# A hybrid encoder on one core: scores ahead of the latents' transposes, and the work between them shared out anew

## Chip, core and metric

One Trainium2 chip, one of its cores. The metric is the device time of one execution in microseconds (us), the median of several runs. All data are float32. Five engines run their own instruction streams and wait for one another through semaphores: TensorE (PE; its weight loads are PEld), VectorE (DVE), ScalarE (ACT), GpSimd (POOL) and SyncE (SP), which issues most of the transfers.

## The reference

Two layers over 512 tokens of width 1024. The part that matters here is the first half of a layer, up to attention:

```python
z = h @ w_in                                   # 512 x 3488; the first 1440 columns here
q_a, k_a, v_a, q_lat, kv_lat, k_rope, gate_a, gate_b = split(z)
qa = apply_rope(rms_norm(q_a), cos_a, sin_a)   # 8 heads of 64
ka = apply_rope(rms_norm(k_a), cos_a, sin_a)   # 2 heads of 64
y_a = gqa_attention(qa, ka, v_a) @ w_proj_a    # softmax(q k^T / 8) v
qb = rms_norm(q_lat, q_a_norm) @ w_q_b         # q_lat: 384 columns
kv = rms_norm(kv_lat, kv_norm) @ w_kv_b        # kv_lat: 256 columns
k_r = apply_rope(k_rope, cos_b, sin_b)         # 32 columns, shared by all heads
y_b = mla_attention(qb.., kv.., k_r)
```

Behind it come the gates, the output projection, a mixture of 16 experts and, after both layers, a final norm.

## The kernel before

Tokens lie in four tiles of 128 on the partitions. The input projection (line 1811) goes into `z` (1440 columns a tile), which ScalarE copies out of PSUM. VectorE norms and rotates queries and keys, four tiles one after the other (`qk_s`), while the projection of the latents still runs. ScalarE squares the latents behind each copy; when all four tiles are done, VectorE adds the epsilon (lines 1278 and 1279), ScalarE takes roots (1007), and VectorE scales the latents in eight instructions (1284, 1285; `lat_s`), then rotates the shared key and copies it to `kr` (1287 to 1292).

Everything is needed with columns on the partitions. `transposes(g, ...)` makes four 128x128 transposes on TensorE into bank `g % 2`, waits first that group `g - 2` has been read (`tr_e`), and counts `tr_r`. Groups TR_QK to TR_QK + 4 are the queries (four) and keys (one), TR_LAT to TR_LAT + 4 the latents (three of q_lat, two of kv_lat). All ten are evacuated by ScalarE in `evac` (line 953), the latents with the norm's gain as scale. TensorE makes all ten before its first scores; TR_KR is the count at which all have been read.

Attention then runs in steps k over 16 "pairs" (units u): one query tile, and two heads h that lie on 64 rows each. In step k TensorE makes the scores of u = k (line 1925, banks 4 to 7), the values' product of u = k - 3 (line 1935, bank 1) and the transposes of the probabilities of u = k - 1 (line 1945, banks 2 and 3). VectorE takes row maxima (line 1337), reciprocals of sums (1329) and scales the probabilities (1331). ScalarE takes exponentials with sums (1025) and copies transposed probabilities to `probT` (1033). Two sets of buffers alternate by u % 2. In the first attention, odd steps also hold parts of the modulation's product (`mod_part`); `mod_part(0)`, a product with a vector of ones into bank 0 (line 1829), runs in step 1.

The buffers of `reg_b` are shared in time: `z` fills it, and `probT` and the bias row `mod_q` lie over its third and fourth tile. GpSimd waits for the last latent's transposes before it loads the bias row (line 836), and `mod_rows(0)` on VectorE wants that row in step 8. The order on each engine is the program's; nothing reorders it.

```python
pe.wait_ge(lat_s, l * 2 + 1)
for c in range(5):
    at = Z_QL + c * P
    transposes(TR_LAT + c, [z[:, t, at:at + P] for t in range(NT)])
pe.wait_ge(tr_e, l * TR + TR_KR)
```

## Time and profile before

| | us |
|---|---|
| median of 3 runs | 1547.74 (1547.1 to 1547.87) |
| the profiled execution | 1547.94 |
| its span, first to last instruction | 1546.0 |
| TensorE busy | 1461.4 (95%) |
| VectorE busy | 615.0 (40%) |
| ScalarE busy | 427.2 (28%) |
| GpSimd busy | 87.1 (6%) |
| mean granted clock of TensorE | 0.982 of full speed |

Times in the rows below are microseconds from the start of the span, and means are nanoseconds. A count such as x8 merges instructions of a kind that follow each other; rows of one engine may overlap, since it starts one instruction while the last one drains. In brackets stands how long the engine had been idle and which instruction released it.

### The profile page before, as it was taken

How to read it: one execution, taken by the hardware profiler on the slowest of the kernel's cores; microseconds unless marked ns; L12 is line 12 of the kernel's file. 1: busy time of each engine (PE TensorE's matmuls, PEld its weight loads, DVE VectorE, ACT ScalarE, POOL GpSimd, SP SyncE). 2: the span in 40 equal slices, each digit the busy share in tenths (PEclk: the TensorE clock that was granted, in tenths of full speed). 3: DMA queues.
4: the chain of work that ended last, by engine and by line, in shares of the span. 5: the costliest groups of instructions: out<-in, count | busy, mean ns of one | idle time of the engine just before them, and what ended most of it. 6: DMA issues, size and time to landing. Idle time of an engine off the chain costs nothing.

```text
span 1546.0 us, 19921 instructions
## 1 busy us (share of the span) xinstructions
PE 1461.4 (95%) x7688; PEld 797.8 (52%) x7689; DVE 615.0 (40%) x1395; ACT 427.2 (28%) x988; POOL 87.1 (6%) x96
## 2 busy tenths in 40 slices
PE   4998999999999799999899899999999969999997
PEld 1565555677754443343346555666776433333333
DVE  0377554565742511111165774464333251111115
ACT  1427565300011211111141565541000122111112
POOL 0000002000000101100000000110000010111000
PEclk8999999999999799999999999999999979999999
DMA  9626073225282799999972703401303368999994
GB/s 361 243 84 247 2 247 107 83 67 151 65 316 97 287 372 392 421 419 422 375 272 109 243 35 122 151 1 41 109 1 152 148 231 340 407 408 420 424 413 188
DMA packets 94874, 346.80 MB, mean 224 GB/s; under 512 B 13738, under 2 KB 37898, under 8 KB 80376
## 3 DMA queue, kind: packets, MB, share of 16 engines
q1 hardware_dynamic: 69152, 305.68, 50.8%
q0 software_dynamic: 8976, 31.40, 5.5%
q10 hardware_dynamic: 16648, 8.40, 1.9%
q8 instruction: 63, 1.03, 0.3%
q14 instruction: 35, 0.29, 0.1%
HBM read 331.55 MB, written 21.00 MB: 228 GB/s over the span
## 4 chain that ended last, share of the span: by engine, by line
PE 87%; DMA 6%; DVE 3%; ACT 2%; issue 1%; DVEq 0%; SPq 0%; POOLq 0%; ACTq 0%
PE bank L2130 18%; PE bank L1868 13%; PE bank L1811 10%; PE bank L2141 9%; PE bank L2036 7%; PE bank L1910 7%; PE bank L1925 5%; PE bank L1935 4%; PE bank L1945 4%; DMA ring<-in_w 3%; PE bank L1851 2%; PE bank L1775 2%; DMA ring<-in_w_ada 1%; PE bank L1740 1%; PE bank L2096 1%
## 5 line engine op out<-in xcount | busy, mean ns | idle before, releaser
L2130 PE MATMUL bank<-ring,reg_b 128*32 128x512 f32 (+2 forms) x1312 | 269.0, 602 | 2.1 <-ACT reg_b L1113 2.1
L1811 PE MATMUL bank<-ring,hT 128*128 128x512 f32 (+3 forms) x512 | 158.9, 471 | 2.4 <-ACT hT L946 2.4
L2130 PEld LDWEIGHTS bank<-ring,reg_b 128*32 128x32 f32 (+2 forms) x1312 | 86.4, 125 | 139.7 <-issue 136.9
L2141 PE MATMUL bank<-ring,reg_b 128*32 128x512 f32 (+2 forms) x768 | 141.5, 594 | 6.8 <-DMA ring<-in_w 5.4
L1811 PEld LDWEIGHTS bank<-ring,hT 128*128 128x128 f32 x512 | 97.7, 192 | 59.0 <-issue 32.2
L1910 PE MATMUL bank<-reg_a,ring 128*128 128x512 f32 x256 | 112.6, 593 | 0.9 <-issue 0.9
L2036 PE MATMUL bank<-ring,reg_b 128*128 128x512 f32 x256 | 113.0, 596 | 0.0
L1113 ACT ACTIVATE reg_b<-bank,cur 128x128 f32<-128x128 f32 x176 | 64.0, 470 | 164.9 <-PE bank L2096 164.9
L1025 ACT ACTIVATE reg_f<-bank,nmax 128x512 f32<-128x512 f32 x128 | 87.2, 684 | 57.2 <-DVE nmax L1337 56.1
L1337 DVE TENSOR_REDUCE nmax<-bank 128x1 f32<-128x512 f32 x128 | 83.7, 685 | 47.9 <-PE bank L1925 47.7
L2141 PEld LDWEIGHTS bank<-ring,reg_b 128*32 128x32 f32 (+2 forms) x768 | 47.6, 123 | 78.7 <-issue 76.1
L1868 PE MATMUL bank<-hT,ring 128*128 128x256 f32 x384 | 88.1, 379 | 0.0
L1637 DVE TENSOR_TENSOR reg_d<-bank,reg_c 128x512 f32<-128x512 f32 x44 | 30.3, 691 | 138.5 <-PE bank L2141 138.5
L2130 PE MATMUL bank<-hT,reg_b 128*32 128x512 f32 (+2 forms) x288 | 84.6, 593 | 0.0
L1868 PEld LDWEIGHTS bank<-hT,ring 128*128 128x128 f32 x384 | 72.8, 190 | 15.8 <-issue 6.7
L1945 PE MATMUL bank<-cst,reg_f 128*128 128x128 f32 x512 | 71.8, 282 | 7.9 <-DVE reg_f L1331 5.1
L1625 DVE TENSOR_TENSOR reg_b<-bank,reg_b 128x512 f32<-128x512 f32 x22 | 15.2, 692 | 159.0 <-ACT reg_b L1120 159.0
L1910 PEld LDWEIGHTS bank<-reg_a,ring 128*128 128x128 f32 x256 | 48.5, 190 | 55.6 <-issue 54.9
L2036 PEld LDWEIGHTS bank<-ring,reg_b 128*128 128x128 f32 x256 | 47.7, 190 | 56.3 <-issue 56.3
L1331 DVE TENSOR_SCALAR reg_f<-reg_f,linv 128x512 f32<-128x512 f32 x128 | 66.2, 517 | 10.3 <-issue 0.4
L1945 PEld LDWEIGHTS bank<-cst,reg_f 128*128 128x128 f32 x512 | 55.4, 142 | 28.1 <-DVE reg_f L1331 18.8
L1630 DVE TENSOR_TENSOR reg_b<-bank,reg_b 128x512 f32<-128x512 f32 x22 | 15.2, 692 | 123.6 <-PE bank L2130 123.6
(305 smaller groups left out, 1832.8 us busy)
## 6 DMA issues: line engine op xcount, KB each, us to landing
ring<-in_w SPq DMA_DIRECT2D x72, 2048.0 KB, 15.4
ring<-in_w_ada SPq DMA_DIRECT2D x19, 2048.0 KB, 11.8
reg_a<-in_w SPq DMA_DIRECT2D x12, 2048.0 KB, 12.7
hT<-in_w SPq DMA_DIRECT2D x12, 2048.0 KB, 15.6
ring<-in_w_in SPq DMA_DIRECT2D x10, 2048.0 KB, 19.3
vb<-in_w_ada ACTq DMA_DIRECT2D x16, 512.0 KB, 3.9
ring<-in_w_o SPq DMA_DIRECT2D x4, 2048.0 KB, 8.1
ring<-in_w_proj_a SPq DMA_DIRECT2D x8, 512.0 KB, 10.7
```

Of the source, the lines that this page charges most:

```text
L1025: A(prob[:, u % 2, h, :], bank[4 + at][:, :], ACT.Exp, bias=nmax[:, at:at + 1], accum_out=lsum[:, at:at + 1]).then_inc(ex_s, 1)
L1113: ins = A(xsT[:, b, cc, :], bank[(p0 + k) % 2][:, c * P:(c + 1) * P], ACT.Identity, scale=scale2(cc), bias=shift2(cc))
L1331: TS(prob[:, u % 2, h, :], prob[:, u % 2, h, :], linv[:, at:at + 1], None, ALU.mult).then_inc(pn_s, 1)
L1337: v.tensor_reduce(nmax[:, at:at + 1], bank[4 + at][:, :], X, ALU.max, negate=True).then_inc(mx_s, 1)
L1811: ins = pe.matmul(bank[z_bank(k)][:, 0:n], hT[:, c, t * P:(t + 1) * P], w[:, c, :], start=c == 0, stop=c == NC - 1)
L1868: ins = pe.matmul(bank[bk][:, half * 256:(half + 1) * 256], w[:, c, :], tokens[:, c, :], start=c == 0, stop=c == 3)
L1910: ins = pe.matmul(branch_bank(j, q)[:, :], w[:, c, (j % 4) * P:(j % 4 + 1) * P], oT[:, c + 4 * q, :], start=c == 0, stop=c == 3)
L1925: pe.matmul(bank[4 + 2 * (u % 2) + h][:, :], q_of(k, h), k_of(k, h), start=True, stop=True).then_inc(s_r, 1)
L1945: ins = pe.transpose(bank[2 + h][:, kc * P:(kc + 1) * P], prob[:, u % 2, h, kc * P:(kc + 1) * P], ident)
L2036: ins = pe.matmul(wo_bank(k)[:, :], mT[:, c, t * P:(t + 1) * P], w[:, c, :], start=c == 0, stop=c == NC - 1)
L2130: ins = pe.matmul(bank[bk][at:at + n, :], xsT[:, p % 2, c, at:at + n], slot(MOE_SLOT[j, m], NC, F)[:, c, :], start=c == 0, stop=c == NC - 1)
L2141: ins = pe.matmul(bank[6 + h][at:at + n, :], uT[:, c, at:at + n], slot(MOE_SLOT[j, 2], 4, D)[:, c, h * 512:(h + 1) * 512], start=c == 0, s ...
```

## The change

Scores of the first pair come right behind the transposes of queries and keys. The latents' five transposes move into the first three steps of attention: two in step 0, one in step 1, two in step 2. VectorE copies query groups 0 and 1 out of PSUM and evacuates latents 1 and 3; ScalarE keeps query groups 2 and 3, the keys, and latents 0, 2 and 4. Since `tr_e` is one count, each evacuation waits for its turn. The shared key's rotation goes to GpSimd in six operations, written straight to `kr`, with a semaphore of its own (`kr_s`), for which ScalarE waits ahead of latent 0. `mod_part(0)` moves from step 1 to step 3, since it shares bank 0 with the transposes. In step 1 VectorE takes the maxima of pair 1 ahead of the scaling of pair 0. The two buffers of `probT` change places.

```diff
--- before.py
+++ after.py
@@ -298,8 +298,8 @@
         tok_w = ring[:, 5, 0:3072].rearrange("p (k c n) -> p k c n", k=3, c=4)
         sum_w = [r.rearrange("p (c n) -> p c n", c=4) for r in (ring[:, 5, 3584:4096], reg_d[:, 2048:2560], reg_b[:, 5120:5632])]
         part = ring[:, 5, 3072:3584].rearrange("p (k n) -> p k n", k=2)
-        probT_a = (pairT(reg_b[:, 4096:5120]), pairT(vb[:, :, :].rearrange("p t n -> p (t n)")))
-        probT_b = (probT_a[0], pairT(reg_c[:, 2048:3072]))
+        probT_a = (pairT(vb[:, :, :].rearrange("p t n -> p (t n)")), pairT(reg_b[:, 4096:5120]))
+        probT_b = (probT_a[1], pairT(reg_c[:, 2048:3072]))
         zsq = reg_f[:, 0:1280].rearrange("p (b n) -> p b n", b=2)
         rot = reg_f[:, 1280:1920].rearrange("p (b n) -> p b n", b=2)
         rot_b = reg_f[:, 0:512].rearrange("p (b n) -> p b n", b=2)
@@ -440,7 +440,8 @@
         zms_s = sem("z_mean_squares")
         zrt_s = sem("z_roots")
         qk_s = sem("heads_rotated")
-        lat_s = sem("latents_normed_then_rotated_key")
+        lat_s = sem("latents_normed")
+        kr_s = sem("shared_key_steps_of_rotation")
         gl_s = sem("layer_gains_loaded")
         s_r = sem("scores_ready")
         mx_s = sem("row_max")
@@ -830,6 +831,17 @@
                 if l < DEPTH - 1:
                     pool.dma_start(bias_c[:, :, :], b_ada[l + 1, 0:2 * D].rearrange("(m p c) -> p m c", m=2, c=NC)).then_inc(nb_s, 16)
 
+                wait(pool, z_e, l * 16 + 16)
+                k1, k2 = z[:, :, Z_KR:Z_KR + 16], z[:, :, Z_KR + 16:Z_KR + RD]
+                pool.tensor_tensor(kr[:, :, 0:16], k1, cos_b, ALU.mult)
+                pool.tensor_tensor(kr[:, :, 16:RD], k2, cos_b, ALU.mult).then_inc(kr_s, 1)
+                wait(pool, kr_s, l * 3 + 1)
+                pool.tensor_tensor(k1, k1, sin_b, ALU.mult)
+                pool.tensor_tensor(k2, k2, sin_b, ALU.mult).then_inc(kr_s, 1)
+                wait(pool, kr_s, l * 3 + 2)
+                pool.tensor_tensor(kr[:, :, 0:16], kr[:, :, 0:16], k2, ALU.subtract)
+                pool.tensor_tensor(kr[:, :, 16:RD], kr[:, :, 16:RD], k1, ALU.add).then_inc(kr_s, 1)
+
                 for g in range(2):
                     if g == 0:
                         wait(pool, tr_r, l * TR + (TR_LAT + 5))
@@ -1005,16 +1017,23 @@
                             A(reg_f[:, QL:QL + KVL], z[:, t, Z_KVL:Z_KVL + KVL], ACT.Square, accum_out=stz[:, t, 11:12]).then_inc(zl_s, 1)
                 act.wait_ge(zms_s, l * 2 + 2)
                 A(stz[:, :, 10:12], stz[:, :, 10:12], ACT.Sqrt).then_inc(zrt_s, 1)
-                for j in range(4):
+                act.wait_ge(tr_e, l * TR + (TR_QK + 2))
+                for j in range(2, 4):
                     evac(l, TR_QK + j, qaT[:, j, :])
                 evac(l, TR_QK + 4, kaT)
                 act.wait_ge(gl_s, l * 64 + 64)
-                for c in range(5):
+                act.wait_ge(kr_s, l * 3 + 3)
+
+                def latent(c):
+
+                    act.wait_ge(tr_e, l * TR + (TR_LAT + c))
                     evac(l, TR_LAT + c, (qlT[:, c, :] if c < 3 else kvlT[:, c - 3, :]), scale=gain_l[:, c:c + 1])
 
                 def attend(u0, n, probT):
 
                     for k in range(n + 1):
+                        if u0 == 0 and k < 2:
+                            latent(2 * k)
                         if k < n:
                             u = u0 + k
                             for h in range(2):
@@ -1024,6 +1043,8 @@
                                     act.wait_ge(pt_r, (l * UNITS + u - 2) * 2 + (h + 1))
                                 A(prob[:, u % 2, h, :], bank[4 + at][:, :], ACT.Exp, bias=nmax[:, at:at + 1],
                                   accum_out=lsum[:, at:at + 1]).then_inc(ex_s, 1)
+                        if u0 == 0 and k == 2:
+                            latent(4)
                         if k >= 1:
                             u = u0 + k - 1
                             for h in range(2):
@@ -1274,6 +1295,9 @@
                     rotate(heads[:, :, 0:32], heads[:, :, 32:64],
                            cos_a[:, t:t + 1, :].broadcast_to([P, QK_HEADS, 32]),
                            sin_a[:, t:t + 1, :].broadcast_to([P, QK_HEADS, 32]), rr[0], rr[1]).then_inc(qk_s, 1)
+                for j in range(2):
+                    v.wait_ge(tr_r, l * TR + (TR_QK + j + 1))
+                    v.tensor_copy(qaT[:, j, :], bank[(TR_QK + j) % 2][:, :]).then_inc(tr_e, 1)
                 v.wait_ge(zl_s, l * NT + NT)
                 TS(stz[:, :, 10:11], stz[:, :, 10:11], 1.0 / QL, EPS, ALU.mult, ALU.add)
                 TS(stz[:, :, 11:12], stz[:, :, 11:12], 1.0 / KVL, EPS, ALU.mult, ALU.add).then_inc(zms_s, 1)
@@ -1284,12 +1308,12 @@
                     TS(z[:, t, Z_QL:Z_QL + QL], z[:, t, Z_QL:Z_QL + QL], stz[:, t, 10:11], None, ALU.mult)
                     ins = TS(z[:, t, Z_KVL:Z_KVL + KVL], z[:, t, Z_KVL:Z_KVL + KVL], stz[:, t, 11:12], None, ALU.mult)
                 ins.then_inc(lat_s, 1)
-                krv = z[:, :, Z_KR:Z_KR + RD]
-                rk2 = [rot[:, k, 0:64].rearrange("p (t n) -> p t n", t=NT) for k in range(2)]
-                rotate(krv[:, :, 0:16], krv[:, :, 16:32], cos_b, sin_b, rk2[0], rk2[1])
-                v.drain()
-                v.tensor_copy(kr[:, :, :], krv).then_inc(lat_s, 1)
-                v.drain()
+
+                def latent(c):
+
+                    v.wait_ge(tr_e, l * TR + (TR_LAT + c))
+                    v.wait_ge(tr_r, l * TR + (TR_LAT + c + 1))
+                    TS(qlT[:, c, :] if c < 3 else kvlT[:, c - 3, :], bank[(TR_LAT + c) % 2][:, :], gain_l[:, c:c + 1], None, ALU.mult).then_inc(tr_e, 1)
 
                 def mod_rows(g):
 
@@ -1320,21 +1344,27 @@
 
                 def attend(u0, n, pairs):
 
+                    def norm(u):
+                        for h in range(2):
+                            at = 2 * (u % 2) + h
+                            v.wait_ge(ex_s, (l * UNITS + u) * 2 + (h + 1))
+                            v.reciprocal(linv[:, at:at + 1], lsum[:, at:at + 1])
+                            v.drain()
+                            TS(prob[:, u % 2, h, :], prob[:, u % 2, h, :], linv[:, at:at + 1], None, ALU.mult).then_inc(pn_s, 1)
+
                     for k in range(n + 3):
-                        if 1 <= k < n + 1:
-                            u = u0 + k - 1
-                            for h in range(2):
-                                at = 2 * (u % 2) + h
-                                v.wait_ge(ex_s, (l * UNITS + u) * 2 + (h + 1))
-                                v.reciprocal(linv[:, at:at + 1], lsum[:, at:at + 1])
-                                v.drain()
-                                TS(prob[:, u % 2, h, :], prob[:, u % 2, h, :], linv[:, at:at + 1], None, ALU.mult).then_inc(pn_s, 1)
+                        if 1 < k < n + 1:
+                            norm(u0 + k - 1)
                         if k < n:
                             u = u0 + k
                             for h in range(2):
                                 at = 2 * (u % 2) + h
                                 v.wait_ge(s_r, (l * UNITS + u) * 2 + (h + 1))
                                 v.tensor_reduce(nmax[:, at:at + 1], bank[4 + at][:, :], X, ALU.max, negate=True).then_inc(mx_s, 1)
+                        if k == 1:
+                            norm(u0)
+                        if u0 == 0 and k in (0, 2):
+                            latent(k + 1)
                         if k >= 3:
                             u = u0 + k - 3
                             c, t = pairs[k - 3]
@@ -1815,11 +1845,13 @@
                 for j in range(4):
                     transposes(TR_QK + j, [z[:, t, j * P:(j + 1) * P] for t in range(NT)])
                 transposes(TR_QK + 4, [z[:, t, 512:640] for t in range(NT)])
-                pe.wait_ge(lat_s, l * 2 + 1)
-                for c in range(5):
+                def latent_transposes(c):
+
+                    if c == 0:
+                        pe.wait_ge(lat_s, l + 1)
                     at = Z_QL + c * P
                     transposes(TR_LAT + c, [z[:, t, at:at + P] for t in range(NT)])
-                pe.wait_ge(tr_e, l * TR + TR_KR)
+                pe.wait_ge(tr_e, l * TR + TR_LAT)
 
                 def mod_part(i):
 
@@ -1923,7 +1955,13 @@
                                 pe.wait_ge(ex_s, (l * UNITS + u - 1) * 2)
                             for h in range(2):
                                 pe.matmul(bank[4 + 2 * (u % 2) + h][:, :], q_of(k, h), k_of(k, h), start=True, stop=True).then_inc(s_r, 1)
-                        if k < n and u0 == 0 and k % 2 == 1:
+                        if u0 == 0 and k < 3:
+                            for c in ((0, 1), (2,), (3, 4))[k]:
+                                latent_transposes(c)
+                        if u0 == 0 and k == 3:
+                            pe.wait_ge(tr_e, l * TR + TR_KR)
+                            mod_part(0)
+                        if 3 < k < n and u0 == 0 and k % 2 == 1:
                             mod_part(k // 2)
                         if k >= 3:
                             u = u0 + k - 3
@@ -1961,7 +1999,7 @@
                         if hf == 0 and g == NT:
 
                             pe.wait_ge(mr_s, l * 2 + 2)
-                            pe.wait_ge(lat_s, l * 2 + 2)
+                            pe.wait_ge(kr_s, l * 3 + 3)
                             for t in range(NT):
                                 ins = pe.transpose(bank[0][0:RD, t * P:(t + 1) * P], kr[:, t, :], ident)
                                 if t % 2:
```

## Rows read from the trace of the kernel before

**Rows 1.** The page: the chain that ended last, share of the span by engine.

```profile
PE 87%; DMA 6%; DVE 3%; ACT 2%; issue 1%; DVEq 0%; SPq 0%; POOLq 0%; ACTq 0%
```

**Rows 2.** Table by stretch, both layers: length, busy time (instructions), granted clock, DMA share, GB/s.

```profile
117.49:138.40 20.91, 16.50 (x105) 9.94 (x103) 12.72 (x39) 15.75 (x34) 0.62 (x1) 0.92 0.99 364
138.40:181.90 43.50, 43.50 (x393) 24.51 (x392) 32.83 (x86) 30.31 (x76) 1.31 (x2) 1.00 0.12 46
866.43:886.58 20.15, 15.12 (x104) 8.78 (x103) 12.71 (x39) 15.65 (x34) 0.63 (x1) 1.00 0.99 362
...
122.00:125.00 3.00, 3.00 (x14) 2.22 (x13) 1.48 (x9) 1.96 (x3) 0.00 (x0) 0.51 1.01 429
```

**Rows 3.** Chain of waits, layer 0, start, length: input projection; one steady step of attention.

```profile
94.87 22.63 PE bank L1811 x86
...
135.36 1.06 PE bank L1925 x4
136.42 1.02 PE bank L1935 x16
137.44 1.02 PE bank L1945 x8
```

**Rows 4.** Timeline, layer 0: start, length, engine, line, operation, tiles, count [idle before <-releaser].

```profile
117.32 1.04 PE L1775 MATMUL bank<-cst,reg_b 128*128 128x128 f32 x8
...
119.01 0.17 DVE L1278 TENSOR_SCALAR stz<-stz 128x4 f32<-128x4 f32 x1 [2.24 <-ACT reg_f L1005]
...
119.40 1.06 ACT L953 ACTIVATE reg_c<-bank 128x512 f32<-128x512 f32 x2
...
119.81 0.42 DVE L1284 TENSOR_SCALAR reg_b<-reg_b,stz 128x384 f32<-128x384 f32 x1
...
121.92 0.35 DVE L1285 TENSOR_SCALAR reg_b<-reg_b,stz 128x256 f32<-128x256 f32 x1
...
126.00 0.66 PE L1775 MATMUL bank<-cst,reg_b 128*128 128x128 f32 x4 [0.28 <-ACT reg_d L953]
...
127.40 1.28 ACT L1025 ACT_TABLE_LOAD   x1
...
127.44 1.99 PE L1925 MATMUL bank<-reg_c 64*128 64x512 f32 x8 [0.78 <-ACT reg_d L953]
...
128.60 1.29 DVE L1337 TENSOR_REDUCE nmax<-bank 128x1 f32<-128x512 f32 x2 [4.90 <-PE bank L1925]
129.32 0.69 ACT L1025 ACTIVATE reg_f<-bank,nmax 128x512 f32<-128x512 f32 x1 [0.64 <-DVE nmax L1337]
...
129.35 1.04 PE L1829 MATMUL bank<-reg_a,ones 128*1 128x512 f32 x8
...
130.13 0.16 DVE L1329 RECIPROCAL linv<-lsum 128x1 f32<-128x1 f32 x1 [0.25 <-ACT reg_f L1025]
...
130.92 1.32 PE L1945 MATMUL bank<-cst,reg_f 128*128 128x128 f32 x8 [0.52 <-DVE reg_f L1331]
...
138.40 1.13 PE L1925 MATMUL bank<-reg_c 64*128 64x512 f32 x4
```

**Rows 5.** Timeline, layer 1: the scores of the fifth step.

```profile
886.58 1.13 PE L1925 MATMUL bank<-reg_c 64*128 64x512 f32 x4
```

**Rows 6.** Groups by form, VectorE: its one copy of 128x512 out of PSUM.

```profile
L1435 DVE COPY hT<-bank 128x512 f32<-128x512 f32 x2 | 1.4, 692 | 1.1 <-PE bank L1775 1.1
```

**Rows 7.** Groups by form, GpSimd: its nearest operation.

```profile
L846 POOL TENSOR_TENSOR ring<-hT 128x1024 f32<-128x1024 f32 x2 | 4.7, 2350 | 112.3 <-PE bank L1861 112.3
```

**Rows 8.** Timeline, GpSimd beside VectorE, layer 0, second half of latent attention.

```profile
256.69 2.54 POOL L849 TENSOR_TENSOR ring<-hT,ring 128x1024 f32<-128x1024 f32 x1 [0.18 <-POOL hT L847]
...
257.40 2.12 DVE L1331 TENSOR_SCALAR reg_f<-reg_f,linv 128x512 f32<-128x512 f32 x1
```

**Rows 9.** Timeline, ScalarE: a table load and the next activation.

```profile
502.73 1.28 ACT L1101 ACT_TABLE_LOAD   x1
504.21 0.26 ACT L1101 ACTIVATE reg_f<-reg_d 128x64 f32<-128x64 f32 x1 [0.20 <-DVE reg_d L1413]
```

## Prediction

> **What bounds the kernel now.** I read the page's chain first: TensorE is 87% of what ended last [rows 1], so only idle time of TensorE can be won. The chain in order of time then showed where it stops being TensorE's own: between the last matmul of the input projection and the steady steps of attention. That matmul ends at 117.49 us in layer 0 (94.87 + 22.63) [rows 3]; in layer 1 the chain leaves it at 866.43, where the stretch of layer 1 begins. A steady step is scores 1.06, values 1.02 and transposes 1.02 us, without a gap [rows 3]. From the fifth step's scores, at 138.40, TensorE is busy for 43.50 of 43.50 us [rows 2]. So I measure both kernels by one mark: how long after the projection the scores of pair 4 start. It is 20.91 us in layer 0 and 20.15 in layer 1 [rows 2]. Per layer the mark holds 40 transposes (5.1 us by the steady step's rate, 1.02 for eight), four scores (4.2), three groups of probability transposes and one of values (4.1), and the one-row product of 1.0 [rows 3, 4]. That is 14.4 us of work, and the 5.7 to 6.5 us that remain a layer are the most that any order could return.
>
> The difference between the layers, 0.76 us, is the clock: layer 0 ran at 0.51 of full speed, the 1.2 GHz level, from 122 to 125 us, and its stretch has 0.92 against 1.00 in layer 1 [rows 2]. TensorE had waited for ScalarE's copies just before that fall, as it did in layer 1 without one; so I don't count on its return, nor on its absence.
>
> In the timeline the order is plain [rows 4]. The first eight transposes are issued at 117.32. Their copies wait on ScalarE, which is still squaring latents until 119.0, and start at 119.40. Then all ten groups pass through two banks and one copying engine; the first scores start at 127.44, though queries and keys were ready long before.
>
> **The change, step by step.** All times here count from the end of the projection.
>
> 1. *Copies of queries and keys.* VectorE copies groups 0 and 1 out of PSUM. Its copy of that size took 0.69 us [rows 6]; two in a row of its PSUM reads took 1.29 [rows 4]. Four transposes took 0.66 us (126.00), and a reader follows within 0.04, so a group can be copied 0.69 after it starts [rows 4]. So: group 0 ready 0.52, copies end 1.21 and 1.82; groups 2 and 3 ready 1.94 and 2.55. The epsilon step of the latents, now behind these copies, starts at 1.82 instead of 1.52 (119.01). ScalarE's first copy follows that step by 0.39 (119.40 after 119.01): 2.21. It ends 2.80, the next 3.30; group 4 is ready 3.53, copied 4.14. Scores of pair 0 start at 4.18, where they started at 9.95.
>
> 2. *Scaling of the latents.* It follows the epsilon step by 0.80 and takes 2.46 with its last instruction (119.81 to 122.27) [rows 4]: 2.62 to 5.08. The rotation of the shared key leaves VectorE, so the row maxima of pair 0 start as soon as they can, 1.16 after the scores (127.44 to 128.60): 5.34, both done 6.63.
>
> 3. *Latents 0 and 1* follow scores 0 on TensorE: 5.24, ready 5.93 and 6.44. ScalarE evacuates latent 0 from 5.93 to 6.62, VectorE latent 1 from 6.65 to 7.34. Scores 1 fill TensorE from 6.27 to 7.33, latent 2 to 7.85.
>
> 4. *The table load.* It sat under the first scores and maxima (127.40 to 128.68, the exponential at 129.32) and cost nothing [rows 4]. Now it stands behind latent 0 and takes 1.28 on the path: 6.63 to 7.91. This is the largest loss inside the change, 1.3 us against an exponential that could start with its maximum at 6.05. Exponentials of pair 0 start 7.93. VectorE's reciprocal follows by 0.81, TensorE's transposes by another 0.79 (129.32, 130.13, 130.92): 9.53 for head 0 and, by the spacing of the reciprocals, 10.22 for head 1. Moving maxima 1 ahead of this normalisation is free: they run 7.43 to 8.72 and the exponential is done at 8.74.
>
> 5. *From 10.22 on TensorE is full.* Head 1's transposes 0.51, scores 2 1.06, latents 3 and 4 1.03, transposes 1 1.02, scores 3 1.06, the one-row product 0.95 to 1.04 (its eight records [rows 4]), values 0 1.02, transposes 2 1.02: 7.7 in all. In between, latent 2 goes before exponential 1 on ScalarE (9.38 to 10.07; exponentials to 11.52), so the normalisation of pair 1 is ready at about 12.3 and its transposes need it at 12.8. Latent 4 follows exponential 2 and ends at 15.1; the one-row product, which shares bank 0 and now waits for it, could start at 14.9. That is 0.2 of idle. Scores 4 start at 18.15.
>
> The gains are 20.91 - 18.15 = 2.8 in layer 0 and 20.15 - 18.15 = 2.0 in layer 1 [rows 2, 5], together 4.8. Behind the mark everything keeps its order, so the probability tiles' swap costs nothing (were a write to wait for its buffer, it would be one copy's half microsecond): each pair still alternates between two buffers, and pair 1's write over the old projection comes behind its transposes, which follow all latents. The bias row that GpSimd loads now waits until 12.8 (was 9.2) and is wanted at pair 8, over ten us later; the cover is ample.
>
> 6. *GpSimd's rotation.* Six operations of 64 elements with two handshakes. ScalarE waits for them before latent 0, at 5.93; behind that wait on its queue are the table load and all exponentials. They can start at about 0.5, when the projection's last copy is out. No such short one is in the trace: the nearest, 1024 elements, takes 2.35 us [rows 7], which by elements alone is 0.15 for 64; I take 0.25 (VectorE needs 0.22 for it in the kernel before) and so an end at 2.4. At 0.15 it ends at 1.8. With the row's whole 2.35 each, the upper bound, it would end at 15 and cost 9 a layer. Nothing is lost up to 0.8 each, if VectorE is not disturbed.
>
> But GpSimd can hold VectorE up: the scaling at 257.40 took 2.12 us, where such a one takes 0.49, and ended with GpSimd's operation of 256.69 to 259.23 [rows 8]. The scalings at 2.62 to 5.08 are of this kind. In the Trainium skill, "SBUF — State Buffer", section "Who interferes with whom", GpSimd and such VectorE instructions take one port pair in turn, whole instructions at a time. By that rule, the trace agrees: 1.63 us were lost to one operation. By my 0.25 the rotation is over before the scalings begin, so the sum keeps only 0.1 a layer for it.
>
> On the table load the notes and the trace part. The Trainium skill, "ScalarE: Activation LUTs", section "What ACT_TABLE_LOAD costs", adds a drain of about 1.38 us to the load; were that so, the sum would be about 2.8 us worse, 1545.8. The next activation came 0.20 after another load, and was then waiting for VectorE [rows 9]; so the row bounds any such tail at 0.20, and the sum takes none.
>
> Sum: 4.8 less 0.2 for the port is 4.6. The profiled execution took 1547.94 around its span of 1546.0, 0.20 above the median of 1547.74; the same difference off the median gives 1543.1.
>
> **Rivals.**
> - *The shared port or a slow GpSimd.* At 0.5 us each the rotation ends near 3.9, two operations stand against the scalings, and latent 0 is about 0.9 later in each layer: a gain of 2.8, 1544.9. For it speaks row 257.40; against it the shortness of the operations. 0.14.
> - *The end is on the other side:* the same place, but each operation long. Latent 0 comes later by what the rotation takes beyond 0.8 each, and from 1.2 to 1.3 each the gain is gone. At 1.5 it ends at 9.9, 4.0 later than ScalarE wants it: layer 0 loses 1.2, layer 1 2.0, 1551.0. Against it: the proportion of elements. 0.05.
> - *A tail behind the table load.* At the row's bound of 0.20 it costs 0.4, 1543.5, inside the forecast's range. Should this load hold the exponential back as long again as its own 1.28, 2.6 are lost, 1545.7; against it stands the 0.20 [rows 9]. 0.04. The Trainium skill's drain, named above, would come to about this.
> - *Given back later.* The expert stages and the layer's start load heavily, and a load that doesn't shift would keep its old time; half the gain lost is 1545.4. Against it: every load waits for work behind attention, none for a fixed time. 0.08.
> - *Clock.* If TensorE falls to the lower level again in this stretch in one layer, up to 0.8 is lost there; if layer 0 no longer does, that is in the sum already. Inside the forecast's own range.
> - *More than this:* if copies and handshakes overlap better, the path to 10.22 shortens; bounded by the idle time above. 0.07 for under 1541.6.
>
> **Numbers.** The forecast with its clock and handshakes, 1541.6 to 1544.5, has 0.62. The range takes the partial gains in: 1541.5 to 1546.0 leaves out 0.07 below and about 0.12 above. A change under 0.2%, 3.1 us, is what a measurement of this kernel can't tell from none. Faster than 1544.6 then has 0.73 (forecast, more, and part of the port's case), within it 0.21, slower 0.06.
>
> **What would show it.** Scores 0 about 4.2 us after the projection; scores 4 about 18.2 in both layers; the table load straight behind latent 0 with the exponential at its end; six GpSimd rows of about 0.25 us ended before VectorE's scalings; no TensorE gap over 0.3 behind pair 0's transposes but the one before the one-row product. The prediction is wrong if those GpSimd rows are near 1 us, if a scaling is stretched, or if the mark moves and the span doesn't follow.

## The result and the profile after

The changed kernel takes 1553.61 us, the median of 7 runs (1551.16 to 1556.82), beside 1547.74 (1547.10 to 1550.81) for the kernel before on the same chip. The ratio is 1.0032, with an interval of 1.0019 to 1.0045: slower by 0.3%, where 1543.1 was forecast. The profiled execution is the longest of the seven, 1556.82 with a span of 1555.1, so its trace holds about 9 us more than the one of before, where the medians differ by 5.9.

The chain of the page has hardly moved (TensorE was 87%) [rows 1]:

```profile
PE 89%; DMA 5%; DVE 3%; ACT 2%; issue 1%; SPq 1%; DVEq 0%; POOLq 0%; ACTq 0%
```

The table by stretch (length, busy time and instructions of PE, PEld, DVE, ACT and POOL, granted clock, DMA share, GB/s). The first two lines are the marks, from the end of the input projection to the fifth step's scores, in layers 0 and 1; the next four run from the first to the fourth scores of a half of the latent attention, two halves in each layer:

```profile
117.35:135.11 17.76, 14.86 (x105) 8.77 (x103) 14.91 (x39) 14.30 (x34) 2.64 (x7) 1.00 0.99 350
870.38:889.84 19.46, 16.43 (x104) 9.42 (x103) 15.11 (x39) 14.30 (x34) 2.66 (x7) 0.91 0.99 356
201.96:210.70 8.74, 7.32 (x31) 3.83 (x29) 6.36 (x14) 5.88 (x14) 0.00 (x0) 1.00 1.04 389
251.31:264.18 12.87, 9.03 (x30) 4.68 (x29) 8.81 (x15) 5.88 (x14) 8.42 (x6) 0.87 0.46 163
956.69:965.43 8.74, 7.32 (x31) 3.83 (x29) 6.36 (x14) 5.88 (x14) 0.00 (x0) 1.00 1.04 386
1006.04:1020.16 14.12, 10.28 (x30) 5.60 (x29) 9.38 (x16) 6.61 (x17) 7.40 (x4) 0.78 0.01 2
259.50:262.50 3.00, 3.00 (x7) 1.77 (x8) 1.32 (x4) 0.60 (x1) 0.59 (x2) 0.50 0.98 350
881.00:884.00 3.00, 3.00 (x10) 1.17 (x9) 1.49 (x5) 1.72 (x5) 0.00 (x0) 0.50 1.01 369
```

Three of the same halves of the kernel before, which the prediction had not read as stretches (the other first half was 7.85 too):

```profile
205.25:213.10 7.85, 7.36 (x31) 3.73 (x30) 5.94 (x14) 4.96 (x13) 0.00 (x0) 1.00 1.04 387
253.71:263.23 9.52, 7.41 (x30) 3.73 (x29) 7.60 (x14) 4.77 (x12) 8.71 (x6) 1.00 0.22 76
...
1001.89:1012.53 10.64, 8.81 (x31) 4.73 (x29) 8.41 (x15) 5.81 (x15) 7.69 (x4) 0.84 0.01 2
```

The marks are where the change was meant to act. They fell from 20.91 to 17.76 us and from 20.15 to 19.46 [rows 2, 5]: 3.8 us were won. In layer 1 the clock ate most of it: 881 to 884 us ran at 0.50, the 1.2 GHz level, and TensorE was busy for 16.43 us there against 14.86 in layer 0. Run 10 below has the same opening at the full clock in both layers, 17.75 and 17.89; there the change is worth 2.4 and 2.3 us a layer, against 20.15 before.

But all four halves of the latent attention, which no part of the change was thought to touch, are longer: 7.85 to 8.74, 9.52 to 12.87, 7.85 to 8.74, 10.64 to 14.12. That is 8.6 us, more than twice the gain. The timeline of VectorE and TensorE at the start of such a half shows why (start, length, engine, line, operation, tiles, count, idle time before and its releaser). After:

```profile
203.02 0.69 DVE L1363 TENSOR_REDUCE nmax<-bank 128x1 f32<-128x512 f32 x1 [7.67 <-PE bank L1957]
...
205.59 0.69 DVE L1363 TENSOR_REDUCE nmax<-bank 128x1 f32<-128x512 f32 x1 [0.17 <-PE bank L1957]
206.20 0.15 DVE L1351 RECIPROCAL linv<-lsum 128x1 f32<-128x1 f32 x1
```

```profile
206.98 1.29 PE L1983 MATMUL bank<-cst,reg_f 128*128 128x128 f32 x8 [1.42 <-DVE reg_f L1353]
```

Before:

```profile
206.31 0.69 DVE L1337 TENSOR_REDUCE nmax<-bank 128x1 f32<-128x512 f32 x1 [7.67 <-PE bank L1925]
207.16 0.69 DVE L1337 TENSOR_REDUCE nmax<-bank 128x1 f32<-128x512 f32 x1 [0.17 <-PE bank L1925]
207.84 0.16 DVE L1329 RECIPROCAL linv<-lsum 128x1 f32<-128x1 f32 x1
```

```profile
208.68 0.60 PE L1945 MATMUL bank<-cst,reg_f 128*128 128x128 f32 x4
```

Before, the normalisation of the first pair stood behind two maxima (207.84); now it stands behind four (206.20). TensorE's transposes come 5.02 us after the first scores (201.96 to 206.98), where it was 3.43 (205.25 to 208.68), and TensorE is idle for 1.42 of that. The two maxima in between have to wait for the second pair's scores (VectorE idle for 0.17 before the last of them), so the first normalisation now waits for these scores too. VectorE's `attend` is one helper for the attention that opens the layer and for both latent halves; the exchange of maxima and normalisation at its second step (`1 < k` and `if k == 1: norm(u0)`) has no condition on `u0`, so it acts in all three. In the second halves it meets GpSimd's differences for the token blocks:

```profile
254.21 2.34 POOL L861 TENSOR_TENSOR ring<-hT,ring 128x1024 f32<-128x1024 f32 x1 [0.18 <-POOL hT L859]
...
255.79 1.05 DVE L1353 TENSOR_SCALAR reg_f<-reg_f,linv 128x512 f32<-128x512 f32 x1
...
256.73 2.34 POOL L863 TENSOR_TENSOR ring<-hT,ring 128x1024 f32<-128x1024 f32 x1 [0.18 <-POOL ring L861]
...
256.89 0.66 PE L1983 MATMUL bank<-cst,reg_f 128*128 128x128 f32 x4 [1.98 <-DVE reg_f L1353]
256.98 2.37 DVE L1353 TENSOR_SCALAR reg_f<-reg_f,linv 128x512 f32<-128x512 f32 x1
...
259.41 1.07 PE L1983 MATMUL bank<-cst,reg_f 128*128 128x128 f32 x4 [1.86 <-DVE reg_f L1353]
```

Two scalings in a row take 1.05 and 2.37 us in place of 0.49, each ending within 0.3 us of the end of a GpSimd operation; TensorE stands idle for 1.98 and then 1.86 us, and from 259.5 it runs at 0.50. Before, one was held up for over a microsecond [rows 8].

The opening itself ran nearly as forecast. Layer 0, timeline:

```profile
117.82 1.29 DVE L1300 COPY reg_c<-bank 128x512 f32<-128x512 f32 x2 [1.38 <-PE bank L1805]
...
118.06 0.31 POOL L836 TENSOR_TENSOR kr<-reg_b,cst 128x64 f32<-128x64 f32 x1 [75.19 <-ACT reg_b L1008]
...
119.90 0.52 POOL L843 TENSOR_TENSOR kr<-kr,reg_b 128x64 f32<-128x64 f32 x1
...
121.39 1.13 PE L1957 MATMUL bank<-reg_c 64*128 64x512 f32 x4 [0.69 <-ACT reg_c L965]
...
122.00 0.34 DVE L1309 TENSOR_SCALAR reg_b<-reg_b,stz 128x256 f32<-128x256 f32 x1
...
123.22 0.69 ACT L965 ACTIVATE reg_d<-bank,gain_l 128x512 f32<-128x512 f32 x1 [1.89 <-PE bank L1805]
...
123.93 1.28 ACT L1044 ACT_TABLE_LOAD   x1
...
125.22 0.69 ACT L1044 ACTIVATE reg_f<-bank,nmax 128x512 f32<-128x512 f32 x1
...
126.81 1.00 PE L1983 MATMUL bank<-cst,reg_f 128*128 128x128 f32 x5 [1.63 <-DVE reg_f L1353]
```

These answer to [rows 4, 6, 7, 9]: copies on VectorE 1.29 for two, the first GpSimd step of the rotation 0.31 and the last 0.52, beside a scaling, scores 0 at 121.39, latent 0 at 123.22, the table load behind it, the exponential at its end, the transposes at 126.81.

### The profile page after: what moved, and what is told of

Read it like the earlier page. It is cut to its first block, busy times and chain, and to the rows that moved or that the text cites. A ratio compares the mean times of both kernels' runs of the same rounds, so it can differ in the third digit from the quotient of the medians.

```text
span 1555.1 us, 19931 instructions
## 1 busy us (share of the span) xinstructions
PE 1469.2 (94%) x7688; PEld 800.4 (51%) x7689; DVE 620.2 (40%) x1389; ACT 424.1 (27%) x980; POOL 90.5 (6%) x108
## 4 chain that ended last, share of the span: by engine, by line
PE 89%; DMA 5%; DVE 3%; ACT 2%; issue 1%; SPq 1%; DVEq 0%; POOLq 0%; ACTq 0%
PE bank L2168 18%; PE bank L1900 12%; PE bank L1841 10%; PE bank L2179 10%; PE bank L2074 7%; PE bank L1942 7%; PE bank L1957 6%; PE bank L1983 4%; PE bank L1973 4%; DMA ring<-in_w 3%; PE bank L1883 2%; PE bank L1805 2%; PE bank L2134 1%; PE bank L1770 1%; PE bank L1893 1%; PE bank L1888 1%
```

## The experiments

The theory after the first look at the trace: the exchange, through the shared helper, costs 0.9 us in each latent half, and in the second halves it also costs a collision with GpSimd. The rivals: GpSimd's rotation or the new split of the work costs the time, or the gain is simply given back in the expert stages. All runs below are of whole kernels; the kernel before was timed beside each call, at 1548.3, 1548.1, 1548.3 and 1548.2 us. "Marks" are those of layers 0 and 1.

**1. The exchange only in the opening attention.** The rest of the change stays.

```diff
-                        if 1 < k < n + 1:
+                        if (1 if u0 else 2) <= k < n + 1:
                             norm(u0 + k - 1)
...
-                        if k == 1:
+                        if k == 1 and u0 == 0:
                             norm(u0)
```

> The changed kernel, but VectorE takes the maxima of the second pair ahead of the scaling of the first only in the first attention; in both halves of the latent attention the old order stands. Theory O (order): the helper is shared, and in the latent attention, where a pair's scores take 1.73 us and not 1.06, the scaling of the first pair waits for scores that are late; the changed kernel's trace loses 0.9 us in each first half and 2.6 to 3.5 in each second half by it, about 8 us in two layers. Theory O expects 1543 to 1546 us, the median of the changed kernel less 8 to 9. Theory C (clock): the time went into more stretches at the lower clock level (ten in the changed kernel's trace against seven), which come from the new order around the first attention; then this kernel stays within 1.5 us of the changed kernel's 1553.6. Theory D (loads): the gain was given back at the end of the expert stage, where the changed kernel waits 3.3 us instead of 1.8 for a load; it also expects no change, 1552 to 1555.

Measured: 1544.65 us (11 runs), ratio 0.9980 (0.9971 to 0.9989). That is 9.0 us below the changed kernel, for two conditions. The stretches:

```profile
118.07:135.82 17.75, 14.85 (x104) 8.76 (x103) 14.90 (x39) 14.28 (x34) 2.65 (x7) 1.00 0.99 352
868.56:888.02 19.46, 16.44 (x105) 9.43 (x103) 15.15 (x39) 14.29 (x34) 2.57 (x7) 0.91 0.99 354
202.67:210.52 7.85, 7.37 (x31) 3.74 (x29) 5.93 (x14) 4.96 (x13) 0.00 (x0) 1.00 1.04 386
...
1003.33:1012.85 9.52, 7.41 (x30) 3.73 (x29) 7.60 (x14) 4.77 (x12) 7.70 (x4) 1.00 0.01 3
```

The marks are those of the changed kernel (17.75, 19.46, with the same lower clock in layer 1), the halves those of the kernel before, the second one of layer 0 with 10.65 us at a clock of 0.84 and that of layer 1 with 9.52 at 1.00. So the loss sits in the halves. The time is inside the 1543 to 1546 expected of the order, and outside what the clock at the opening (within 1.5 us of 1553.6) or the loads (1552 to 1555) would have given.

**2. The exchange alone, in the kernel before,** through the same helper:

```diff
-                        if 1 <= k < n + 1:
+                        if 1 < k < n + 1:
...
+                        if k == 1:
+                            norm(u0)
```

> The kernel before with one edit: in the second step of every attention the maxima of the second pair go ahead of the scaling of the first. Theory O expects the loss alone: 1547.7 plus 7 to 9, so 1554.5 to 1557, with the first attention's mark (fifth scores 20.9 us after the projection in layer 0) unmoved and the first probability transposes of each latent half about 0.9 us later in the first half and over 2.5 in the second. Theories C and D expect the time of the kernel before within 1.5 us.

Measured: 1559.39 us (5 runs), ratio 1.0074 (1.0061 to 1.0088), 11 us slower. The halves are 8.74, 13.93, 9.10 and 13.74 us, the second ones at a granted clock of 0.75; the marks 19.96 and 19.95. The loss is larger than the 7 to 9 us expected. The exchange makes it without any of the other parts.

**3. The change without the exchange** (`1 <= k` everywhere, no `norm(u0)` at `k == 1`).

> The changed kernel with the old order of maxima and scaling in all attentions, the first too. Theory O: what it has against the kernel with the swap in the first attention alone is what the swap is worth there. There the maxima of pair 1 stand between 7.3 and 8.7 us after the projection, under the table load and the exponential; put behind the scaling they end at about 11.0 instead of 8.7, and exponential 1 starts at 10.4 instead of 9.7, so its transposes come later by about 0.7 to 1.3 us at most, part of it in slack. Expected 0.5 to 2.5 us slower than the kernel with the swap in the first attention alone, 1544 to 1547.5. Theories C and D expect 1552 to 1555.

Measured: 1545.83 us (11 runs), ratio 0.9984 (0.9975 to 0.9993). Marks 19.35 and 19.52, both with a clock of 0.91. The median is 1.2 us above run 1's, as expected (0.5 to 2.5), but the intervals overlap. In the marks TensorE is idle for 2.92 and 3.04 us, in run 1 for 2.90 and 3.02: the exchange changed nothing there but that layer 0 was spared the lower clock in run 1's trace. Run 12 comes back to what the exchange is worth in the opening attention.

**4. Run 1 with the table load moved** in front of ScalarE's waits for the gains and the rotated key, by an exponential of one column:

```diff
                 evac(l, TR_QK + 4, kaT)
+                A(warm[:, :], ones[:, 0:1], ACT.Exp)
                 act.wait_ge(gl_s, l * 64 + 64)
                 act.wait_ge(kr_s, l * 3 + 3)
```

> The swap in the first attention alone, and one tiny exponential of a column of ones on ScalarE between the keys' copy and latent 0, so that the table load falls there, where ScalarE sat idle for 1.9 us (121.33 to 123.22 in the changed kernel's trace). My prediction had the load of 1.28 us on the path of the first exponential. If so, this is 1.2 us a layer faster than the same kernel without it: 2 to 2.6 us, so 1541 to 1543.5. The rival: the exponential of pair 0 then waits for something else that is late by as much (the maxima end at 6.6 us after the projection, against a start at 7.9), or TensorE has other idle time to fill there; then under 1 us.

Measured: 1543.28 us (6 runs), ratio 0.9964 (0.9950 to 0.9978). ScalarE's timeline, layer 0:

```profile
122.85 1.28 ACT L1024 ACT_TABLE_LOAD   x1
...
124.72 0.69 ACT L965 ACTIVATE reg_d<-bank,gain_l 128x512 f32<-128x512 f32 x1 [0.37 <-PE bank L1806]
125.31 0.68 ACT L1045 ACTIVATE reg_f<-bank,nmax 128x512 f32<-128x512 f32 x1
```

The load lies in ScalarE's idle time now, and the exponential follows latent 0's copy: 6.46 us after the projection in place of 7.87. But the mark of layer 0 moves only from 17.75 to 17.52, where I had expected 1.2 us a layer; that of layer 1 is 17.64, at the full clock. The time is inside the 1541 to 1543.5 expected, but the median is only 1.4 us under run 1's, with intervals that overlap, so the time alone shows no gain.

**5 and 6. How much of the second halves is GpSimd.** GpSimd's four differences are cut to 8 columns a block, in the kernel before with the exchange (5) and without it (6). This leaves nearly all of the token blocks out, and the products made from them are wrong. The kernel then does more work further on (7840 matmuls in run 6 where the kernel before has 7688; I take it that the tokens are routed to other experts), so the times stand near 1740 us, far from what was expected of either run, and are compared with one another only.

```diff
-                pool.tensor_tensor(tok_w[:, 0], b12, b11, ALU.subtract).then_inc(tw_s, 1)
+                pool.tensor_tensor(tok_w[:, 0, :, q], b12[:, :, q], b11[:, :, q], ALU.subtract).then_inc(tw_s, 1)
```

> The kernel before with the swap in every attention, and GpSimd's four token-block differences cut from 256 to 8 columns a chunk: it leaves out nearly all of that work, so the gates' products are formed from stale numbers. Beside the kernel before cut in the same way it shows what the order alone costs. Theory O with the port: in the second latent halves 0.9 us are the order and some 2.5 are VectorE scalings that wait for GpSimd's long operations. Then the loss of the swap here is 4 x 0.9, so 3 to 4.5 us, where it was 11 with the blocks whole, and the second halves look like the first: the fourth scores 8.7 us after the first. If the port has no part in it, the second halves keep a loss of over 2.5 us each.

> The kernel before with the same cut of GpSimd's token-block differences, which leaves out nearly all of that work. In its trace one scaling per layer took 2.12 us instead of 0.49, and one 0.84. Theory: the second halves then run like the first ones, fourth scores 7.85 us after the first instead of 9.5 to 10.6, so this is 3 to 5 us faster than the kernel before, 1543 to 1545. If the stretched scalings were hidden, it is within 1 us of it.

Measured: 1741.05 and 1735.31 us (4 runs each), 5.7 apart. A second and a first half with the exchange, and a second one without it (those of layer 1 are 8.74 and 7.85 as well):

```profile
253.94:262.68 8.74, 7.33 (x30) 3.84 (x29) 6.36 (x14) 5.89 (x14) 0.71 (x2) 1.00 1.03 360
1050.61:1061.18 10.57, 8.80 (x31) 4.93 (x29) 6.37 (x15) 5.88 (x14) 0.00 (x0) 0.84 1.04 388
```

```profile
253.51:261.36 7.85, 7.37 (x30) 3.73 (x29) 5.94 (x14) 4.97 (x13) 0.71 (x2) 1.00 1.14 401
```

Without GpSimd's long operations a second half is as short as a first one in either order. So the order by itself costs 0.89 a half. The line of 10.57 is a first half that fell to the lower clock behind an idle time of 1.77 us, with no GpSimd operation in it: the order alone can bring the clock down too. With it the two runs are further apart than the 3 to 4.5 us expected.

**7. Run 4 with the shared key's rotation back on VectorE,** behind the scalings.

> The kernel with the table load ahead and the swap in the first attention alone, but the shared key's rotation back on VectorE, behind the scaling of the latents, as it stood before. It takes 1.3 us there (122.18 to 123.7 in the kernel before), so the row maxima of pair 0 start at about 6.5 us after the projection instead of 5.2, and ScalarE's wait for the shared key ends at 6.5 instead of 5.9. Expected 1 to 1.4 us slower a layer, 2 to 2.8 in all: 1545 to 1546. The rival, that GpSimd's part brings nothing since the path runs over latent 0 and the exponentials anyway: within 1 us of the same kernel with GpSimd's rotation, 1543.3.

Measured: 1545.22 us (11 runs), ratio 0.9983 (0.9970 to 0.9995), 1.9 above run 4, with intervals that overlap. The marks are 21.38 and 20.13, at clocks of 0.84 and 0.92. TensorE is busy for 2.8 and 1.6 us longer in them and idle for 1.0 and 0.9 longer (3.70 in both against 2.68 and 2.81 in run 4). So by the traces GpSimd's rotation gains 0.9 to 1.0 us a layer by itself, which the times can't confirm; it isn't where the time went.

**8. Run 4 with each GpSimd difference in four instructions** of 256 elements instead of one of 1024, the same work.

```diff
+                def in_four(dst, a, b):
+                    for c in range(4):
+                        ins = pool.tensor_tensor(dst[:, c], a[:, c], b[:, c], ALU.subtract)
+                    ins.then_inc(tw_s, 1)
-                pool.tensor_tensor(tok_w[:, 0], b12, b11, ALU.subtract).then_inc(tw_s, 1)
+                in_four(tok_w[:, 0], b12, b11)
```

> The kernel with the table load ahead, and each of GpSimd's four token-block differences of 1024 elements cut into four instructions of 256, the same work. An instruction that holds VectorE up would hold it for about 0.6 us and not 2.35. If VectorE gets its turn between them, the second halves lose at most 0.6 us to each of two scalings instead of 2.0 in all: 0.5 to 1.3 us a layer, 1 to 2.6 together, so 1541 to 1542.5. The rival: GpSimd's next instruction is always in line first, and VectorE waits as long as before; then 1543.3 and the stretched scalings stay near 2 us.

Measured: 1540.30 us (5 runs), ratio 0.9954 (0.9940 to 0.9967). The second half of layer 0 (8.46 us in layer 1), and VectorE in it:

```profile
249.72:258.17 8.45, 7.60 (x30) 3.73 (x29) 6.66 (x14) 4.77 (x12) 8.09 (x13) 1.00 0.00 1
```

```profile
252.56 1.02 DVE L1358 TENSOR_SCALAR reg_f<-reg_f,linv 128x512 f32<-128x512 f32 x1
...
253.73 0.75 DVE L1358 TENSOR_SCALAR reg_f<-reg_f,linv 128x512 f32<-128x512 f32 x1
```

8.45 us in place of 9.52 or 10.64: 3.3 us over both layers, and 3.0 in the median beside run 4; no run of the one reaches the other's (1539.30 to 1540.82 against 1540.89 to 1546.03). It is more than the 1541 to 1542.5 expected.

**9. Run 8 with the copies of query groups 0 and 1 back on ScalarE.**

> The kernel of e8_blocks_in_four (1540.3 us), with the two copies of query groups 0 and 1 behind each projection back on ScalarE. My theory: ScalarE squares the latents for about 1.5 us after the projection, and then makes all five copies one after the other, so the scores that open the stage start 0.3 to 1.2 us later in each layer and the whole comes to 1540.5 to 1542.7 us. The rival: the last of the copies is late for another reason (the keys' transposes), and moving two copies to VectorE gave nothing: within 0.5 us of 1540.3.

Measured: 1543.09 us (6 runs, 1541.08 to 1545.32), ratio 0.9968 (0.9956 to 0.9980). The mark of layer 0, beside 18.77 in layer 1:

```profile
117.72:136.57 18.85, 14.73 (x104) 8.76 (x102) 13.69 (x37) 15.80 (x37) 2.65 (x7) 1.00 0.99 356
```

1.3 and 1.1 us later than in run 8 (17.52 and 17.65), and 2.8 in the median, a little over my bound of 1542.7. VectorE's share in the copies is worth that much.

**10. The changed kernel with its blocks in four instructions.**

> The changed kernel itself (scores of the next step in the exchanged order in all attention stages), with GpSimd's differences for the token blocks cut into four instructions of 256 elements each, the same work. My theory: the exchanged order costs 0.9 us in each of the four latent halves whatever GpSimd does, and the rest of the loss (about 2.4 us in each second half) is the wait of VectorE's long instructions for the port that it shares with GpSimd; so the fourth scores of the second halves come at 9 to 10 us after the first in place of 12.9 and 14.1, and the time is 1547 to 1550 us. The rival, that the order alone makes the loss: fourth scores stay near 13 us and the time above 1552 us.

Measured: 1546.70 us (11 runs), ratio 0.9988 (0.9979 to 0.9997), just under the 1547 to 1550 expected, 6.9 below the changed kernel. The second half of layer 0 (10.79 us in layer 1):

```profile
251.98:262.84 10.86, 8.94 (x31) 4.72 (x30) 7.59 (x15) 5.88 (x14) 10.50 (x16) 0.84 0.01 2
```

I had expected 9 to 10 us for them; they are 10.8 because TensorE was at 0.84. Busy 8.94 us of 10.86, it was idle for 1.92; in the changed kernel 12.87 less 9.03 is 3.84. So the idle time fell by 1.9 us a half while the lower clock stayed. Not all of the 6.9 us is the shorter blocks' doing: in the traces 1.6 of it is the mark of layer 1 (19.46 to 17.89), which kept the full clock here.

**11. Run 8 with eight instructions of 128 elements.**

> The kernel of e8_blocks_in_four, with the differences cut into eight instructions of 128 elements each. If a VectorE instruction waits at most for the one GpSimd instruction that runs, its longest wait falls from about 0.7 to about 0.4 us, and the fourth scores of the second halves move from 8.45 towards 7.85 us: 1539.3 to 1540.3 us. The rival: eight instructions take GpSimd longer in all, its last block lands later, and the time is 1540.3 to 1542 us.

Measured: 1539.87 us (5 runs, 1538.12 to 1542.24), ratio 0.9944 (0.9931 to 0.9957). The second halves are 8.01 us, shorter as expected; the time is in the expected 1539.3 to 1540.3 but can't be told from run 8's.

**12. Run 11 without the exchange in the opening attention either.**

> The kernel of e11_blocks_in_eight (1539.87 us), with the exchanged order taken out of the attention that opens the layer as well, so that the row maxima of pair 1 stand behind the normalisation of pair 0 everywhere. My theory: with the table load out of the way the exchange is worth only what e1 and e3 differed by less their fall of the clock, 0.2 to 0.5 us a layer at the mark (17.7 to 18.2 us in place of 17.51 and 17.64), and 0 to 1 us in the time: 1539.9 to 1541. The rival: the exchange spares a lower clock too, because the gap of TensorE ahead of the third scores grows without it; the marks are then near 19.4 us and the time 1542 to 1544 us.

Measured: 1540.44 us (6 runs, 1536.55 to 1542.63), ratio 0.9942 (0.9927 to 0.9957). The time is as expected, but at the marks both of my theories (17.7 to 18.2, or near 19.4) miss:

```profile
117.69:134.91 17.22, 15.09 (x106) 8.72 (x104) 14.80 (x39) 14.61 (x35) 2.64 (x7) 1.00 0.99 350
...
251.19:260.48 9.29, 7.57 (x30) 3.73 (x29) 8.16 (x16) 5.10 (x13) 8.56 (x21) 1.00 0.00 1
```

The marks, 17.22 and 17.36, are shorter than with the exchange (17.51 and 17.64 in run 11), by 0.29 and 0.28 us, and no lower clock came. Once the table load is out of the way, the exchange costs in the opening attention too: TensorE's first transposes of probabilities come 8.03 us after the projection here, and 9.26 with the exchange (run 8, the same opening). The second line, 9.29 us (8.02 in layer 1), has one scaling that took 2.15 us beside GpSimd's short instructions; it takes the gain away again in the trace, and the medians of runs 11 and 12 can't be told apart.

## Why the prediction was wrong

**The step that failed** is in the prediction's step 5: "Behind the mark everything keeps its order". It doesn't. The exchange sits in a helper that three stages call, and step 4 priced it in one of them ("Moving maxima 1 ahead of this normalisation is free"). In the latent halves no table load makes the exponentials late, the first normalisation is wanted at once, and two maxima ahead of it delay TensorE: 0.89 us a half where the prediction had nothing. For the prediction nothing was read there but one scaling [rows 8], for the port. Undoing it in those halves alone gives 1544.65 us, inside the range of 1541.5 to 1546.0. The prediction's own last sign of being wrong, that the mark moves and the span doesn't follow, is what came.

What the exchange costs, from the tables of before and after, in the four halves together, 8.6 us:
- The order: 8.74 less 7.85 is 0.89 a half (runs 5 and 6), 3.6 in all.
- The collision with GpSimd: in the old order 1.63 (9.52 less 7.41 busy is 2.11 idle, against 0.48 with short operations); in the exchanged order 2.42 (3.84 idle against 1.42). That is 0.8 more in a second half, 1.6 in all (worked out at the full clock; layer 1 before, at 0.84, has 1.83 idle and would give 0.3 more).
- The clock: TensorE was busy for 9.03 and 10.28 us where 7.32 does at the full clock, 4.7 together; before, 8.81 where 7.41 does, in one half, 1.4. So 3.3 more.

The three add up to 8.5. I take this division as worked out and not as shown by a run of its own: what made the lower clock come wasn't isolated. In the changed kernel's second halves it came behind idle times of TensorE of 1.98 and 1.86 us. All six second halves of the exchanged order with GpSimd's full work (after, run 2, and in short instructions run 10) were at 0.75 to 0.87; of the ten in the old order with the long instructions (before, runs 1, 3, 4, 7) five were at 0.84; of the eight in the old order with short ones (runs 8, 9, 11, 12) none. The clock fell in one first half of the exchanged order as well (run 5).

**Steps 1 to 3 held.** Scores 0 came 4.04 us after the projection (forecast 4.18), latent 0 at 5.87 (5.93), the scalings ended 4.99 (5.08). Run 9 shows that VectorE's copies carry 1.1 to 1.3 us a layer of it.

**Step 4 held in its time and failed in its worth.** The load stood on the path, 6.58 to 7.86 (forecast 6.63 to 7.91), the exponential came 0.01 behind it, and there was no tail: "A tail behind the table load" is dead. The Trainium skill, "ScalarE: Activation LUTs", section "What ACT_TABLE_LOAD costs", sets a drain of about 1.38 us behind the load; by that rule the exponential would have begun near 126.6, and the trace has 125.22. (The sum that the prediction gives for this rule, 1545.8, should be 1545.9.) But "the largest loss inside the change, 1.3 us" is too much at the mark. With the load moved the exponential comes 1.41 earlier, but with the exchange the transposes come only 0.2 earlier (9.26 after the projection in run 8, 9.46 in the changed kernel), because the maxima of pair 1 stand in the way; the mark gains 0.24. With the exchange out as well (run 12) the transposes come at 8.03 and the mark gains 0.54. Against run 3, which has the old order too, run 12's idle time in the mark of layer 0 is 0.8 us shorter (2.13 against 2.92).

**Step 5's mark** was forecast at 18.15 and is 17.76 at the full clock, so 2.4 us a layer were won where 2.0 stood; TensorE has no idle time behind pair 0's transposes, where 0.2 was expected. Of the clock the prediction said "up to 0.8 is lost there"; layer 1 lost 1.6 (19.46 against 17.89 in run 10).

**Step 6 held in what counts.** Five of the six operations took 0.31 to 0.33 us, the last 0.52 beside a scaling. They ended at 3.07, later than the 2.4 forecast and not before VectorE's scalings began (2.47), but latent 0 wanted them only at 5.87, and the scalings took 2.52 in all where they had taken 2.46. The rival of the shared port was priced in the opening attention, where it costs next to nothing; it stood in the second latent halves, which the prediction itself cites [rows 8].

**The rivals.** "Given back later" did not decide: with the exchange out of the halves, 3.6 of the 4.6 us forecast came through (1548.3 to 1544.65). In the profiled execution TensorE waits longer for the experts' weights (3.30 us before 753.98 against 1.79 before, and 2.00 against 0.75 near 1490); its span is 9.1 us longer, of which 4.8 are told above and 2.8 are these waits. Behind the first wait TensorE ran at a granted clock of 0.57 for 3 us (754 to 757), and what had taken 7.01 us took 8.70: 1.7 more. These come to 9.3, and what is left was not split up (1494 to 1498 ran at 0.64, for one). No run tested the waits, and all of this is one execution each. The rival with a GpSimd far too slow had the sign and nearly the size, 1551.0, by luck: its cause isn't there, as the operations took 0.31 to 0.52 us.

## What to carry over

When a diff edits a helper, list its callers first and price the edit in each. An order that is free where something else makes the next step late can cost time where nothing does; here two row maxima ahead of a normalisation were free in one stage and cost 0.9 us in each of four other places, with a longer collision and a lower clock in two of them. Where VectorE's scalings on the path to TensorE grow long beside GpSimd's long instructions, try to cut these first: a few lines gave 3 us here, nearly as much as the change with its exchange confined (3.6). The best version, runs 8, 11 and 12, stands at 1540 us, 0.5 to 0.6% under the kernel before.

## What was not expected of the hardware

**A short GpSimd instruction does not bound VectorE's wait by its own length.** In run 12 a scaling of 128x512 waited through a row of instructions of 0.42 us each (timeline; the POOL line is five of them):

```profile
252.83 2.09 POOL L861 TENSOR_TENSOR hT<-hT 128x128 f32<-128x128 f32 x5
...
253.06 2.15 DVE L1359 TENSOR_SCALAR reg_f<-reg_f,linv 128x512 f32<-128x512 f32 x1
```

In run 11 the same scaling, at the same place beside the same instructions, took 0.50:

```profile
253.96 0.50 DVE L1359 TENSOR_SCALAR reg_f<-reg_f,linv 128x512 f32<-128x512 f32 x1
```

The Trainium skill, "SBUF — State Buffer", section "Who interferes with whom", describes an exclusive lock on the port. The stalls of 2.37 and 2.12 us beside instructions of 2.34 to 2.54 agree with that. Were the lock passed on after each instruction, the wait in run 12 could not be over about 0.4 us; the trace has 1.66 more than the usual 0.49. What decides between the two outcomes stays open.

**The lower clock adds to a stall.** In the second halves the idle time of the exchanged order was 3.84 us in both layers, to the hundredth; the clock then took 1.71 us more in one and 2.96 in the other. A stall of TensorE should be priced with what the clock does behind it, from rows at both levels.
